# Prompt attention: probabilities normalised while they are turned, through a product with a diagonal matrix

### What is the reference?

```python
logits = q @ k.T * E ** -0.5 + bias            # masked: NEG_BIG, for A outside the chosen keys
prob = softmax(logits)                          # rows: queries
o = prob @ v                                    # (queries, 64) per head
```

### Which lines change?

The spread products, the ScalarE copy of their result and VectorE's multiplication are gone. VectorE takes the reciprocals of unit s - 1 at the start of step s, before the bias of unit s; ScalarE writes two 128 x 128 diagonals (identity times the reciprocal of each row, one for each head) before the Exp of unit s; TensorE turns the probabilities by an ordinary product with that diagonal in the place of the transpose with the identity; ScalarE copies the finished outputs from PSUM to the mixer's tile. The diagonals have one buffer for each mixer (for a pair of heads).

```diff
-OSB = [QZA, SC + 6144]
+ADG = [QZA, SC + 6144]
...
+        def row_norm(k, hh):
+            return U[:, ADG[k] + hh * P:ADG[k] + (hh + 1) * P]
...
@@ TensorE, values(u) @@
-                            mm(PS[hh * 64:hh * 64 + 64, 6, 0:P], v_at(h, j), U[:, o:o + P], start=j == 0, stop=j == i,
-                               skip_group_check=True)
-                    pe.wait_ge(at_rc, k * NU + u + 1)
-                    for hh in range(2):
-                        x = 2 * (u % 2) + hh
-                        m = mm(PS[hh * 64:hh * 64 + 64, 6, P:2 * P], bc(RC[:, x], 1, 64), ident, start=True, stop=True,
-                               skip_group_check=True)
+                            m = mm(PS[hh * 64:hh * 64 + 64, 6, 0:P], v_at(h, j), U[:, o:o + P], start=j == 0,
+                                   stop=j == i, skip_group_check=True)
                     m.then_inc(at_pv, 1)
@@ TensorE, turn(u) @@
-                        pe.wait_ge(at_exp, 2 * (k * NU + u) + hh + 1)
+                        pe.wait_ge(at_dg, 2 * (k * NU + u) + hh + 1)
...
-                            m = pe.transpose(PS[:, TURN_AT[G % 3], (j % 4) * P:(j % 4 + 1) * P], U[:, o:o + P], ident)
+                            m = mm(PS[:, TURN_AT[G % 3], (j % 4) * P:(j % 4 + 1) * P], U[:, o:o + P], row_norm(k, hh),
+                                   start=True, stop=True)
@@ ScalarE, attend(k), step s @@
+                    if 1 <= s < NU + 1:
+                        u = s - 1
+                        act.wait_ge(at_rc, k * NU + u + 1)
+                        if k * NU + u >= 1:
+                            act.wait_ge(at_tr, k * NG + GT[k][u])
+                        for hh in range(2):
+                            x = 2 * (u % 2) + hh
+                            act.activation(row_norm(k, hh), ident, ACT.Copy, scale=RC[:, x:x + 1]).then_inc(at_dg, 1)
...
                     if s >= 2:
-                        u = s - 2
-                        act.wait_ge(at_pv, k * NU + u + 1)
-                        if k * NU + u >= 2:
-                            act.wait_ge(at_mix, k * NU + u - 1)
-                        o = OSB[k] + (u % 2) * P
-                        copy(U[:, o:o + P], PS[:, 6, P:2 * P]).then_inc(at_rb, 1)
+                        p, i = UNITS[k][s - 2]
+                        act.wait_ge(at_pv, k * NU + s - 1)
+                        copy((mixa, mixc)[k][:, p, i * P:(i + 1) * P], PS[:, 6, 0:P]).then_inc(at_mix, 1)
@@ VectorE, attend(k), step s @@
+                    if 1 <= s < NU + 1:
+                        u = s - 1
+                        x = 2 * (u % 2)
+                        v.wait_ge(at_exp, 2 * (k * NU + u) + 2)
+                        if k * NU + u >= 2:
+                            v.wait_ge(at_dg, 2 * (k * NU + u - 1))
+                        v.reciprocal(RC[:, x:x + 2], RS[:, x:x + 2]).then_inc(at_rc, 1)
                     if s < NU:
...
                     if 1 <= s < NU + 1:
                         u = s - 1
-                        x = 2 * (u % 2)
-                        v.wait_ge(at_exp, 2 * (k * NU + u) + 2)
-                        if k * NU + u >= 2:
-                            v.wait_ge(at_pv, k * NU + u - 1)
-                        v.reciprocal(RC[:, x:x + 2], RS[:, x:x + 2]).then_inc(at_rc, 1)
...
-                    if s >= 2:
-                        u = s - 2
-                        p, i = UNITS[k][u]
-                        v.wait_ge(at_rb, k * NU + u + 1)
-                        o = OSB[k] + (u % 2) * P
-                        tt(out=(mixa, mixc)[k][:, p, i * P:(i + 1) * P], in0=PS[:, 6, 0:P], in1=U[:, o:o + P],
-                           op=ALU.mult).then_inc(at_mix, 1)
```

More of the change, by code:

```diff
@@ L246, in build @@
         bi_in = [sem("bi_in0"), sem("bi_in1")]
-        at_qk, at_add, at_exp, at_rc, at_tr, at_pt, at_pv, at_rb, at_mix = map(
-            sem, ("at_qk", "at_add", "at_exp", "at_rc", "at_tr", "at_pt", "at_pv", "at_rb", "at_mix"))
+        at_qk, at_add, at_exp, at_rc, at_dg, at_tr, at_pt, at_pv, at_mix = map(
+            sem, ("at_qk", "at_add", "at_exp", "at_rc", "at_dg", "at_tr", "at_pt", "at_pv", "at_mix"))
         qz0, qz = sem("qz0"), sem("qz")
```

### What did one profiled run look like?

The page is one execution under the profiler, slowest core; times in us unless marked ns, Lnnn a source line. Parts: engine busy times, 40 slices in busy tenths (PEclk is TensorE's granted clock), DMA queues, the critical chain, the costliest instruction groups (busy, mean ns, idle before and its releaser), DMA issues.

```text
span 3029.2 us, 61547 instructions
## 1 busy us (share of the span) xinstructions
PE 2889.0 (95%) x23632; PEld 2671.8 (88%) x23648; DVE 2127.4 (70%) x3715; ACT 1008.5 (33%) x1719; POOL 811.9 (27%) x882
## 2 busy tenths in 40 slices
PE   7999999998999999999989999999899999999996
PEld 6799985767899999999978999767688999999996
DVE  5699986797464444598848999766965544447887
ACT  3422123243233333343433221223323333334334
POOL 4252510000023333244341543000100332233532
PEclk9999999999999999999999999999999999999998
DMA  7343435243112222332143543443310222224323
GB/s 271 106 150 126 148 117 224 87 133 114 42 51 77 85 85 85 113 137 92 56 139 102 155 146 128 188 186 97 119 65 28 85 85 80 75 71 157 101 79 106
DMA packets 139283, 340.26 MB, mean 112 GB/s; under 512 B 20661, under 2 KB 72006, under 8 KB 135030
## 3 DMA queue, kind: packets, MB, share of 16 engines
q1 hardware_dynamic: 90050, 177.19, 16.4%
q0 software_dynamic: 33088, 102.84, 11.0%
q10 hardware_dynamic: 15844, 56.20, 5.3%
HBM read 266.11 MB, written 74.53 MB: 112 GB/s over the span
## 4 chain that ended last, share of the span: by engine, by line
PE 81%; DVE 10%; issue 3%; ACT 2%; DVEq 2%; DMA 1%; POOL 0%; SPq 0%; ACTq 0%; POOLq 0%
PE PS L1610 25%; PE PS L1175 15%; PE PS L1643 12%; PE PS L1189 5%; PE PS L1548 3%; PE PS L1020 2%; PE PS L1519 2%; PE PS L1521 2%; PE PS L1520 2%; PE PS L1099 2%; PE PS L1412 2%; PE PS L1121 1%; PE PS L1140 1%; DVE U L2693 1%; DVE U L2517 1%
## 5 line engine op out<-in xcount | busy, mean ns | idle before, releaser
L2429 DVE TENSOR_TENSOR RGR<-WS,RGR 128x512 fp32r<-128x512 f32 (+2 forms) x504 | 349.0, 693 | 284.3 <-ACT RGR L1704 283.6
L1704 ACT ACTIVATE RGR<-WS 128x512 fp32r<-128x512 f32 (+3 forms) x510 | 292.8, 576 | 525.9 <-PE PS L1610 251.4
L751 POOL TENSOR_TENSOR WS<-WS 128x512 f32<-128x512 f32 (+2 forms) x288 | 393.1, 1375 | 178.9 <-DMA WS<-wjobs 85.3
L706 POOL DMA_DIRECT2D WS<-wjobs x176 | 94.7, 538 | 964.3 <-DVE RGR L2429 606.9
L2542 DVE TENSOR_SCALAR_CACHE_REDUCE U<-U,smu 128x384 bf16<-128x384 f32 (+5 forms) x396 | 348.5, 943 | 6.6 <-issue 0.9
L1610 PE MATMUL PS<-XBR,RGR 128*128 128x264 f32 x2560 | 341.0, 284 | 1.8 <-DVE U L2440 1.1
L1704 ACT ACTIVATE U<-PS 128x528 f32<-128x528 f32 (+12 forms) x326 | 158.6, 498 | 528.0 <-PE PS L1610 229.3
L1610 PEld LDWEIGHTS PS<-XBR,RGR 128*128 128x128 f32 x2560 | 323.5, 188 | 2.6 <-issue 1.4
L1643 PE MATMUL PS<-XBR,RGR 128*128 128x264 f32 x1760 | 242.2, 284 | 0.0
L736 POOL TENSOR_TENSOR WSR<-WS,HNHR 128x1024 fp32r<-128x1024 f32 x50 | 121.6, 2438 | 412.4 <-ACT HNHR L1704 412.4
L1643 PEld LDWEIGHTS PS<-XBR,RGR 128*128 128x128 f32 x1760 | 225.6, 188 | 0.0
(11 more groups left out here) (375 smaller groups left out, 5582.0 us busy)
## 6 DMA issues: line engine op xcount, KB each, us to landing
WS<-wjobs POOLq DMA_DIRECT2D x113, 512.0 KB, 3.8
WS<-wjobs ACTq DMA_DIRECT2D x50, 512.0 KB, 4.5
hmid<-U SPq DMA_DIRECT2D x44, 528.0 KB, 2.7
WS<-wjobs POOLq DMA_DIRECT2D x48, 384.0 KB, 3.4
Hn<-ckT SPq DMA_DIRECT2D x16, 896.0 KB, 10.8
U<-hmid SPq DMA_DIRECT2D x16, 792.0 KB, 6.9
U<-kT_pool SPq DMA_DIRECT2D x160, 64.0 KB, 2.0
xres<-U SPq DMA_DIRECT2D x2, 4224.0 KB, 16.3
```

Source lines behind the costliest of these rows:

```text
L706: pool.dma_start(slot(j % NJOBS, n), wjobs[bass.ds(L * NJOBS + j, 1), :, 0:n].rearrange("a p n -> (a p) n")).then_inc(w_in[j % NJOBS % NSL ...
L751: pool.tensor_tensor(out=plain(p, to, g), in0=plain(p, a, g), in1=plain(p, b, g), op=op).then_inc(fw_sum, 1)
L1704: return act.activation(out, in_, ACT.Copy)
L2429: tt(out=lo, in0=plain(p, i, g), in1=hi.bitcast(F32), op=ALU.subtract).then_inc(wp_lo, 1)
```

### How fast was the old version?

| what | value |
|---|---|
| time, median of 3 runs | 3034.73 us (3034.09 to 3038.99) |
| profiled execution, its own time | 3030.9 us |
| its span in the trace | 3029.2 us |
| granted TensorE clock, mean | 0.98 |
| PE busy | 2889.0 us (95%) |
| DVE busy | 2127.4 us (70%) |
| ACT busy | 1008.5 us (33%) |
| chain that ended last | PE 81%, DVE 10%, issue 3%, ACT 2%, DVEq 2% |

### What was predicted before the run?

TensorE was taken to bound the kernel, with VectorE joining the chain in mixer C's large steps. Turns +66, spreads -20, diagonals +3 and give-back -10 made +39 us, so 3074 us; it predicted 3073 us, range 3055 to 3090 us.

### What happened to the run time?

New time over old: 1.013, so slower.

The changed kernel takes 3071.59 us (median of 4 runs, 3069.51 to 3088.98) against 3034.41 us before (4 runs, 3030.73 to 3038.99). That is 37.2 us slower. The ratio over all runs is 1.013, 95% interval 1.0112 to 1.0148 (the two medians alone give 1.0123).

A forecast was written before the change was run, and what follows sets the result against it.

The forecast's parts named there:

- The price of a product: TensorE's turns: an ordinary f32 product takes 264 ns against 150 ns for a transpose, about 115 ns more each.
- The turns at +66 us: The 576 turns as products cost about 115 ns more each, 66 us in all, nearly all on TensorE.
- The give-back: Slower turns hide VectorE's copies (waits of 6.7 us) and part of mixer C's VectorE-bound time, some 10 us.
- The removed spreads at -20 us: Spreads on TensorE, 27.1 us busy for 64 units, leave the chain; taken as 20 us saved.
- The diagonals at +3 us: 128 ScalarE operations of about 0.25 us, off the path in large units; longer chain in small ones, some 3 us.
- The way to the other side: A product costs TensorE no more than a transpose, giving 3009 us; chance of faster 0.04.

### Why was the prediction right, and where its terms were wrong?

The prediction was 3073 us; the time is 3071.6 us. The main cause is the one it named: the turns by a product cost TensorE more than the transposes did. An ordinary f32 product of 128 x 128 by 128 leaves two records on TensorE and a transpose one, and the busy time is 259 ns for 150 ns a turn. With products put in place of the transposes and nothing else changed, the kernel before took 3075.6 us instead of 3034.6 us (+41.0 us). In kernels with neither spreads nor diagonals the same exchange cost 41.3 us. With the transposes put back alone, the changed kernel took 3030.4 us instead of 3071.6 us by the medians (-41.2 us), but that median falls between two groups of runs, and the runs whose granted clock is like the changed kernel's give -50 us.

- The price of a product was read from 14 products with a diagonal elsewhere in the kernel before: 264 ns for 150 ns a transpose. The 576 turns then measured 259 ns, and their busy time rose by 63 us where 66 us were forecast. The page "FP8 and Floating Point Precision" of the Trainium skill (TensorE Precision Notes) says that true FP32 takes four passes through the array; the trace shows two records for each product and no count of passes. "Perfetto Trace Analysis" of the Trainium skill (Optimizing Tensor Performance, Transposes) asks to use a transpose and not a standard matmul for what is logically a transpose; the 41 us that the standard product cost here agree.
- The turns at +66 us, less 10 us that slower turns were to give back, made 56 us and measured 41 us. This is the first mis-sized term: 62 us more busy time left 41 us, so about 21 us came back and not 10. The give-back was thought of as VectorE's copies and part of mixer C. With the product alone, TensorE's idle time in the four attention stages fell from 31.4 to 18.1 us, its busy time rose by 60.0 us, and the stages by 46.7 us. Of these 13.3 us of idle time 8.6 us came back in mixer A, where the forecast had TensorE nearly without a gap, and 4.7 us in mixer C. In mixer C VectorE had set the pace before: TensorE's matmuls were 18 us of the chain in a stage of 68.7 us, and with the product alone 75 of 81.9 us. So a first part of TensorE's growth was hidden there. The span outside the stages was 3.7 us shorter, for which no cause was isolated.
- The removed spreads at -20 us: spreads, their ScalarE copies and VectorE's multiplications together measured 18.7 us with transposes (the kernel with neither diagonals nor spreads took 3015.9 us instead of 3034.6 us) and 18.3 us with products. Right in size; what the spreads alone cost was not measured.
- The diagonals at +3 us measured 14.3 us: without reciprocals and diagonals, and with products by the identity, the kernel took 3057.3 us instead of 3071.6 us. This is the second mis-sized term, and the worst in proportion. One part of it was the duration: the forecast had 0.25 us, about what a ScalarE copy of 128 x 128 out of PSUM takes in the trace (0.258 us), and a diagonal took 0.394 us. The page "ScalarE: Activation LUTs" of the Trainium skill (What ACT_TABLE_LOAD costs) gives 186 ns plus 0.833 ns an element and some 93 ns for an operand by pointer. By it, a diagonal is estimated at 386 ns, and the trace agrees with 394 ns. That the diagonals are off the path in large units was right: the 12 waits for them all stand at small units. The larger part of the error was the wait there. Before, the turn of the first head waited for its own Exp alone; now it waits for both heads' row sums, the reciprocal and a diagonal. TensorE's waits for ScalarE before the turns are 14.4 us with diagonals and 4.7 us without, and of the 12.7 us by which the stages differ 11.2 us are mixer C's, whose units begin and end small. Some 4 to 5 us of the 14 are the reciprocal's queueing behind a rotary operation of 1.25 us on VectorE: with these operations three steps earlier, the waits in the last steps fell by 4.0 us. In the traced executions some 3 us more, by estimate, go with a lower granted clock at the start of mixer C (0.57 and 0.62 in a stretch of 4 us, 1.00 without diagonals).
- The measured steps from the kernel before to the changed one are -18.7 us (no spreads, copies and multiplications), +41.3 us (products) and +14.3 us (diagonals), in sum +37 us. They add up by construction, since each is the difference to the kernel before it. In the other order, with the diagonals put in first, the lower group of runs gives some +6 us for the diagonals and +50 us for the products: the two prices are not independent. The forecast had 56 + 3 - 20 = +39 us, so one term was too large by 15 us and another too small by 11 us. That these two nearly cancel is luck; the direction and the main cause are not.
- The way to the other side, that a product costs no more than a transpose, fell: all three exchanges cost 41 us or more.

### What carries over to other kernels?

To fold a scale into a transpose looks free, since the multiplication is already there, but in this f32 kernel it turned a one-record transpose into a two-record product: 41 us for 576 blocks and 14 us for the diagonals, against 18.7 us for the scaling that they replaced. Other data types were not tried. Compare busy time for each block of both forms and not the mean duration of a record, which was 286 and 285 ns. Before a per-row factor is moved from the output of an attention to its input, see what the input waited for: here a factor that needs the whole row's sum, a reciprocal and one more engine put all of them ahead of the next matmul, and the small units had too little work to hide it (all 12 waits for diagonals stand there). And when an engine gets slower work, look in its chain for stretches in which another engine sets the pace: a part of the growth is hidden there, here 13 of 60 us.

### What did the runs show of the hardware?

The granted TensorE clock in the attention stages was 0.95 to 0.98 with transposes in the kernel before, and 0.98 to 1.00 with the products alone. In the rows below it falls at the small first units. Busy times in stretches of mixer A's start, in the kernel before:

```profile
444.00:448.00 4.00, 1.27 (x9) 0.60 (x8) 1.29 (x8) 0.70 (x3) 0.00 (x0) 1.00 0.69 193
448.00:452.00 4.00, 3.04 (x20) 2.00 (x22) 1.51 (x10) 2.07 (x11) 0.00 (x0) 0.74 1.02 422
452.00:456.00 4.00, 4.00 (x20) 1.77 (x18) 1.78 (x8) 1.88 (x8) 0.00 (x0) 0.50 1.02 423
```

and with the product alone put in:

```profile
444.00:448.00 4.00, 1.82 (x14) 1.20 (x12) 1.93 (x11) 1.65 (x7) 0.00 (x0) 1.00 0.98 309
448.00:452.00 4.00, 4.00 (x24) 2.71 (x20) 1.71 (x9) 1.37 (x7) 0.00 (x0) 0.57 1.04 430
452.00:456.00 4.00, 3.51 (x33) 2.11 (x31) 2.69 (x13) 1.92 (x7) 0.00 (x0) 1.00 1.02 421
```

TensorE was busy 1.27 of 4 us before the clock fell to its lower level (0.50, 1.2 of 2.4 GHz) in the kernel before, where it was still down from 452 to 456 us; with products TensorE was busy 1.82 us, the clock fell as well (0.57) and was back at 1.00 from 452 us on. One minus the granted clock, times the length, is 11.4 us summed over the four stages of the kernel before and 5.6 us with the product alone. So an estimate of up to 6 us of what came back is clock; that was not isolated.

The page "TensorE: Matmul & The Clock Gate" of the Trainium skill (Part 4: PE-mode transpose) says that a transpose doesn't count as busy for the clock in the same way. The two kernels above agree in direction, but other rows don't: the changed kernel, with products, has 0.96 to 0.98 in its stages, and the kernel with transposes and neither spreads nor diagonals has 1.00 in its last one. No run here isolates it.
